# Hybrid decoder trunk on one NeuronCore: head 0 alone is normed and roped ahead of the second attention, the other heads in its first 13 steps, and the gate products are dealt anew

## Chip, core and metric

The kernel runs on one core of a Trainium2 chip. The metric is device time in microseconds (us) of one execution. The core's engines run programs of their own and meet at semaphores: PE (TensorE) does the matrix products, DVE (VectorE) the elementwise work and reductions, ACT (ScalarE) copies, rounding and functions, POOL (GpSimd) some elementwise work, SP (SyncE) issues nearly all transfers.

## What is computed

One layer of a trunk of width 1024 over 1024 positions. An input projection feeds three branches; their outputs are projected, multiplied by sigmoid gates and summed; an output projection and a convolutional gated FFN follow. The part that the change touches, from the reference:

```python
q = jnp.einsum('bsr,rhd->bshd', rms_norm(c_q, q_lat_norm_g), w_uq)       # 4 heads of 64 + 32
kv = jnp.einsum('bsr,rhd->bshd', rms_norm(c_kv, kv_lat_norm_g), w_ukv)
k_mla = jnp.concatenate([k_nope, k_rope], axis=-1)
q_mla = apply_rope_tail(rms_norm(q, mla_q_norm_g), cos, sin)
k_mla = apply_rope_tail(rms_norm(k_mla, mla_k_norm_g), cos, sin)
o_mla = causal_block_attention(q_mla, k_mla, v_mla).reshape(bsz, seq, MLA_WIDTH)
...
gates = jax.nn.sigmoid(gate_logits.reshape(bsz, seq, N_BRANCHES, D_MODEL))
projected = jnp.einsum('bsnw,nwd->bsnd', branches, w_branch)
merged = jnp.einsum('bsnd,bsnd->bsd', gates, projected)
```

`o_fox` is a second attention of the same causal form without a rotary part, and `o_s5` a state-space branch that ends in a Gelu and a gated product.

## The kernel before

**Order of the stages.** Input projection, latents and the first attention's operands (`stage_in`), the first attention (`stage_fox`, "FOX"), then `stage_mla`: projections from the latents, norm and rope, and the second attention ("MLA"); then S5, the combine of the branches with the gates, the output projection and the FFN. Each product in full precision is three passes over operands split into a rounded part (`hi`, by ACT) and a rest (`lo`, by DVE or POOL).

**Attention.** Both attentions run one class, `Attention`, for 4 heads of 8 blocks of 128 queries: 32 steps. A step is: scores into PSUM on PE; maximum of a row on DVE (`maximum`); exponential and row sum on ACT (`exponent`); reciprocal and scaling on DVE (`norm`); transposes of the probabilities on PE (`turn`); their split on ACT and DVE (`split_hi`, `split_lo`); products with the values on PE. q and k of a head are also transposed and split, in two halves of 4 tiles, during the head ahead of it; those of head 0 in front of step 0.

**Gate products as filler.** The gate logits are 24 units (128 rows of one branch's gate) of 48 matmuls. PE's program calls `fill.tensor(pe, n)` wherever it would have to wait, which issues the next n of these 1152 matmuls (L642). A unit has two halves of 24. When a half is done, ACT copies it out of its PSUM bank (L677) into one staging buffer and SP stores it to `scr_gate` (L624); the next half of the same bank must wait for that copy, the next copy for the store. The weights of a unit are loaded by SP (L615), split by ACT (L666) and POOL (L685). The tables set how many matmuls go where: `FOX_FILL` and `MLA_FILL` have a pair for each step (`ahead`: between the scores and the transposes; `behind`: ahead of the step's last transpose, or behind it where there is one alone), the `OPENING` pairs stand in front of step 0, the rest are counts of units.

**Norm and rope ahead of MLA.** DVE forms mean squares; POOL raises them to the power -1/2 (L1220, for each half of the positions); ACT splits the values (L1258), DVE their rests (L1363). Then DVE norms and ropes all four heads: for k, and then for q, two operations of 128x3072 (L1367, L1368: scale, gain) and six of 128x512 (L1371 to L1376: the rotation). Behind the last, semaphore `prep` lets PE transpose (L783). Beside this PE runs gate products.

**S5 and the tail.** PE runs 192 gate matmuls in its first phase, around small products, and 144 in its second, while DVE scans; then the y products (L1570 to L1572) wait for the scan (`s_rdy`), ACT applies the Gelu (L1503), and PE transposes y (L1581). SP's queue holds, in this order, the stores of the last units, a wait for all stores (`all_stored`), the GLU weights (L1464), and the combine's first loads (branch weights L2317, gates L2312), which wait for the last y product.

## Time and profile before

| | us |
|---|---|
| three runs: median (lowest, highest) | 1481.26 (1479.65, 1484.79) |
| the profiled execution | 1479.21 |
| its span, first to last instruction | 1477.3 |
| busy: PE, DVE, ACT, POOL | 1435.3, 1000.1, 652.2, 136.2 |
| FOX attention, from the trace | 173 to 330 |
| norm and rope ahead of MLA | 375 to 412 |
| MLA attention | 412 to 553 |
| S5, up to the last y product | 555 to 660 |
| combine and output projection, FFN | 660 to 1477 |

A run's time is the span and 1.9 us around it. Matmuls overlap in the array, so a row's duration is longer than the distance between two of them, and times of groups of matmuls are read from start to start. A wait is shown in square brackets ahead of the instruction that waited, with the instruction that released it.

### The profile page before, as it was taken

The page shows a single profiled execution, that of the slowest core. Times are in us where ns is not written, and L with a number is a line of the kernel's source. Part 1 is how long each engine was busy: PE and PEld are TensorE (multiplying, and loading weights), DVE is VectorE, ACT ScalarE, POOL GpSimd, SP SyncE. Part 2 cuts the span into 40 slices and gives each one's busy share as a digit, 9 for nine tenths or more (in the row PEclk, how much of TensorE's full clock was granted, in tenths as well). Part 3 has the DMA queues.
Part 4 walks back from the last instruction along what each step waited for, and adds up shares of the span by engine and source line. Part 5 has one row for each costly group of instructions (what it writes and reads, how often), then busy time and mean ns, then how long its engine had stood idle before and what let it go on. Part 6 is the DMA issues. An engine that isn't in the chain of part 4 may idle for free.

```text
span 1477.3 us, 18928 instructions
## 1 busy us (share of the span) xinstructions
PE 1435.3 (97%) x7090; PEld 1209.2 (82%) x7090; DVE 1000.1 (68%) x1393; ACT 652.2 (44%) x1061; POOL 136.2 (9%) x116
## 2 busy tenths in 40 slices
PE   7999999999989999998999999999999999999998
PEld 6999888888867887786788888888888888888887
DVE  5213556655866657757846778878877877679786
ACT  6230345545345542226523355555555554444332
POOL 1001610101411003102200000000000000000000
PEclk9999999999999999999999999999999999999999
DMA  7202021132221114226762312222222221891222
GB/s 254 70 1 89 29 72 36 58 115 69 72 54 41 46 37 115 52 92 219 233 219 87 98 44 86 87 86 86 86 86 77 81 86 59 323 387 58 86 78 79
DMA packets 130245, 148.93 MB, mean 101 GB/s; under 512 B 11178, under 2 KB 95069, under 8 KB 129885
## 3 DMA queue, kind: packets, MB, share of 16 engines
q1 hardware_dynamic: 129968, 147.68, 30.4%
q8 instruction: 56, 0.92, 0.3%
q14 instruction: 32, 0.26, 0.1%
q10 hardware_dynamic: 189, 0.08, 0.0%
HBM read 110.83 MB, written 36.31 MB: 100 GB/s over the span
## 4 chain that ended last, share of the span: by engine, by line
PE 52%; DVE 5%; issue 2%; ACT 1%; DMA 1%; POOL 1%; DVEq 0%; POOLq 0%; ACTq 0%; SPq 0%
PE ps L1954 28%; PE ps L2261 5%; PE ps L2262 5%; PE ps L2263 5%; PE ps L2833 2%; PE ps L2831 2%; PE ps L2832 2%; PE ps L642 2%; DMA plain_arena<-in_w_branch 1%; DVE plain_arena L2357 1%; POOL split_arena L2339 1%; PE ps L2863 0%; PE ps L2350 0%; DVE plain_arena L1094 0%; DVE plain_arena L2621 0%
## 5 line engine op out<-in xcount | busy, mean ns | idle before, releaser
L1954 PE MATMUL ps<-split_arena 128*128 128x512 f32 x1320 | 306.8, 389 | 0.0
L642 PE MATMUL ps<-split_arena 128*128 128x512 f32 x1152 | 289.6, 399 | 5.8 <-ACT plain_arena L677 3.0
L1954 PEld LDWEIGHTS ps<-split_arena 128*128 128x128 f32 x1320 | 247.4, 188 | 51.6 <-issue 0.3
L642 PEld LDWEIGHTS ps<-split_arena 128*128 128x128 f32 x1152 | 208.8, 188 | 47.5 <-issue 7.6
L2137 ACT ACTIVATE down_ops<-down_all 128x1024 fp32r<-128x1024 f32 x77 | 81.6, 1062 | 115.2 <-PE ps L2263 113.4
L1954 PE MATMUL ps<-up_b,split_arena 128*128 128x512 f32 x528 | 126.5, 389 | 0.0
L2156 DVE TENSOR_TENSOR down_ops<-down_all,down_ops 128x1024 fp32r<-128x1024 f32 x77 | 94.0, 1222 | 46.3 <-ACT down_ops L2137 46.1
L2261 PE MATMUL ps<-down_ops 128*128 128x512 f32 x308 | 119.9, 389 | 0.5 <-DVE down_ops L2156 0.5
L2262 PE MATMUL ps<-down_ops 128*128 128x512 f32 x308 | 119.8, 389 | 0.0
L2263 PE MATMUL ps<-down_ops 128*128 128x512 f32 x308 | 119.8, 389 | 0.0
L1954 PEld LDWEIGHTS ps<-up_b,split_arena 128*128 128x128 f32 x528 | 99.1, 188 | 20.6
L350 PE MATMUL ps<-split_arena 128*128 128x426 f32 (+1 forms) x256 | 93.2, 364 | 2.5 <-DVE split_arena L213 2.5
L685 POOL TENSOR_TENSOR split_arena<-plain_arena,split_arena 128x1024 fp32r<-128x1024 f32 x24 | 62.9, 2622 | 325.1 <-ACT split_arena L666 325.1
L351 PE MATMUL ps<-split_arena 128*128 128x426 f32 (+1 forms) x256 | 91.8, 359 | 0.0
L352 PE MATMUL ps<-split_arena 128*128 128x426 f32 (+1 forms) x256 | 91.6, 358 | 0.0
L957 DVE TENSOR_REDUCE stat<-ps 128x1 f32<-128x128 f32 (+3 forms) x64 | 48.3, 755 | 53.6 <-PE ps L799 53.5
L2350 PE MATMUL ps<-split_arena 128*128 128x512 f32 x288 | 68.6, 395 | 6.0 <-POOL split_arena L2339 2.8
L1882 DVE TENSOR_TENSOR split_arena<-up_s,split_arena 128x512 fp32r<-128x512 f32 x88 | 60.4, 687 | 18.3 <-ACT split_arena L1827 18.2
L2350 PEld LDWEIGHTS ps<-split_arena 128*128 128x128 f32 x288 | 53.3, 188 | 21.0 <-POOL split_arena L2339 7.9
L677 ACT ACTIVATE plain_arena<-ps 128x512 f32<-128x512 f32 x48 | 28.7, 598 | 92.9 <-DMA scr_gate<-plain_arena 46.9
L2261 PEld LDWEIGHTS ps<-down_ops 128*128 128x128 f32 x308 | 57.8, 188 | 12.9 <-DVE down_ops L2156 0.9
L2263 PEld LDWEIGHTS ps<-down_ops 128*128 128x128 f32 x308 | 57.8, 188 | 12.1
(360 smaller groups left out, 2473.0 us busy)
## 6 DMA issues: line engine op xcount, KB each, us to landing
plain_arena<-in_w_in SPq DMA_DIRECT2D x24, 512.0 KB, 4.2
scr_gate<-plain_arena SPq DMA_DIRECT2D x48, 256.0 KB, 2.0
plain_arena<-scr_gate SPq DMA_DIRECT2D x24, 512.0 KB, 4.4
plain_arena<-in_w_up SPq DMA_DIRECT2D x22, 512.0 KB, 5.1
up_raw<-in_w_up SPq DMA_DIRECT2D x22, 512.0 KB, 4.7
scr_act<-plain_arena SPq DMA_DIRECT2D x22, 512.0 KB, 2.7
down_all<-scr_act SPq DMA_DIRECT2D x18, 512.0 KB, 8.8
down_all<-in_w_down SPq DMA_DIRECT2D x18, 512.0 KB, 9.6
```

The costliest lines, as they stand in the source:

```text
L350: nc.tensor.matmul(o, hi, wh, start=(k == 0), stop=False)
L351: nc.tensor.matmul(o, hi, wl, start=False, stop=False)
L352: mm = nc.tensor.matmul(o, lo, wh, start=False, stop=(k == KD - 1))
L642: mm = nc.tensor.matmul(m.ps[:, self.banks[half], :], w[:, k, :], src[:, k, h * BANK:(h + 1) * BANK], start=(j == 0), stop=(j == self.PER_ ...
L685: self.m.nc.gpsimd.tensor_tensor(self.w_lo[u % 2], self.raw, f32(self.w_hi[u % 2]), ALU.subtract).then_inc(self.lo, 1)
L1954: mm = nc.tensor.matmul(o, self.w[j][w][:, k, :], self.h[j][k][h], start=(j in self.OPENS and k == 0 and n == 0), stop=(k == self.HK - 1 a ...
L2137: self.m.nc.scalar.activation(self.hi_of[n % 3], self.pair(n)[0], ACT.Copy).then_inc(self.hi, 1)
L2156: self.m.nc.vector.tensor_tensor(self.lo_of[n % 3], self.pair(n)[0], f32(self.hi_of[n % 3]), ALU.subtract).then_inc(self.lo, 1)
L2261: nc.tensor.matmul(o, a_hi[:, cut], b_hi, start=(k == 0 and j in self.OPENS), stop=False, skip_group_check=True)
L2262: nc.tensor.matmul(o, a_hi[:, cut], b_lo, start=False, stop=False, skip_group_check=True)
L2263: mm = nc.tensor.matmul(o, a_lo[:, cut], b_hi, start=False, stop=(k == HF - 1), skip_group_check=True)
L2350: mm = nc.tensor.matmul(proj_ps[u % 2][:, cut], w[:, k, :], src[:, 2 * n + k, cut], start=(k == 0 and w is hi and src is m.br_hi), stop=(k ...
```

## The change

**Norm and rope.** Ahead of MLA, DVE now handles head 0 alone, in two halves of 4 tiles, k and q each; `prep` counts the halves, and PE waits for 1 and for 2. A scale is one operation with the row factors and one with the gain of the rotary part; the gain of the first 64 columns moves into the splits of the transposed q and k (as FOX has it), for which two columns of gains are loaded in the prologue. Heads 1 to 3 are handled by `later(dve, s)`, at the end of steps 0, 1, 2 and 4 to 12: a scale (all 8 tiles) and a rope in turn, k ahead of q. PE's transposes of those heads wait for them (`rows_ready`). POOL's second power is cut in two, head 0's columns first, one weight split, then the other heads' columns. ACT touches the exponential early, behind the sines, and copies head 0's k first. The rests of two heads' values, the k rope of heads 1 to 3 and two copies of sine and cosine stand behind head 0's transposes' splits (`between`).

**Filler.** Ahead of MLA 36 matmuls in place of 153, with 16 and 4 as the opening in place of 6 and 9. MLA's steps get 304 in place of 240: 88 in the first head, 72 in each later one, where each had 60. FOX's sum stays, its table changes at the first two steps and at steps 5 to 7 of a head. S5 gets 216 in its first phase, 160 in its second ahead of the y products, and 8 behind them. ACT also copies a finished half right behind the filler `ahead`.

**Tail of S5.** SP loads the GLU weights ahead of the last unit's stores; the wait for all stores stands behind the last of these, ahead of the combine's loads. PE's wait for the last copy moves from ahead of the y transposes to behind them.

The core of the diff:

```diff
-FOX_FIRST, FOX_ATT, MLA_FIRST, MLA_PREP, MLA_ATT, S5_FIRST, S5_SECOND = 1, 6, 1, 4, 5, 4, 3
+FOX_FIRST, FOX_ATT, MLA_FIRST, MLA_PREP, MLA_ATT, S5_UNITS = 1, 6, 1, 2, 6, 8
+S5_FIRST_HALVES = 9
 FOX_UNITS = FOX_FIRST + FOX_ATT
 MLA_UNITS = MLA_FIRST + MLA_PREP + MLA_ATT
-S5_UNITS = S5_FIRST + S5_SECOND
 assert FOX_UNITS + MLA_UNITS + S5_UNITS == 3 * KD
 HALF_UNIT = GateFill.PER_HALF
 UNIT = 2 * HALF_UNIT
-FOX_OPENING, MLA_OPENING = (14, 4), (6, 9)
-
-
-FOX_FILL = ([(0, 15), (0, 15), (2, 10), (0, 12), (0, 12), (0, 12), (6, 6), (4, 8)] +
-            [(0, 8), (0, 8), (2, 6), (0, 8), (0, 8), (0, 8), (8, 4), (6, 6)] * (H - 1))
-MLA_FILL = ([(0, 7), (0, 7), (2, 4), (0, 4), (0, 8), (0, 8), (6, 2), (4, 8)] +
-            [(0, 6), (0, 6), (2, 6), (0, 8), (0, 8), (0, 8), (6, 2), (4, 4)]) * (H // 2)
-assert sum(FOX_OPENING) + sum(map(sum, FOX_FILL)) == FOX_UNITS * UNIT and sum(map(sum, MLA_FILL)) == MLA_ATT * UNIT
+FOX_OPENING, MLA_OPENING = (14, 4), (16, 4)
+
+
+LATER_HEADS = [(0, 8), (0, 8), (2, 6), (0, 8), (0, 8), (0, 4), (4, 6), (8, 10)] * (H - 1)
+FIRST_HEAD = [(2, 10), (0, 12), (0, 12), (0, 6), (6, 6), (8, 10)]
+FOX_FILL = [(10, 5), (4, 11)] + FIRST_HEAD + LATER_HEADS
+MLA_FILL = [(8, 0), (4, 4)] + FIRST_HEAD + LATER_HEADS
+MLA_BEFORE = UNIT // 2
+MLA_BEHIND = (MLA_PREP + MLA_ATT) * UNIT - MLA_BEFORE - sum(MLA_OPENING) - sum(map(sum, MLA_FILL))
+assert sum(FOX_OPENING) + sum(map(sum, FOX_FILL)) == FOX_UNITS * UNIT
...
     def ready(pe, half):
-        if half == 0:
-            pe.wait_ge(prep, 1)
+        pe.wait_ge(prep, half + 1)
+
+    def rows_ready(pe, what, h):
+        pe.wait_ge(rows, 2 * h - (1 if what == "q" else 0))
...
+    def later(dve, s):
+        if s not in LATER:
+            return
+        h, which, turned = LATER[s]
+        if turned:
+            rope(which, h, slice(0, TT), kept_rope[:, 0], kept_rope[:, 1], [kept_tmp[:, i] for i in range(2)]).then_inc(rows, 1)
+        else:
+            dve.wait_ge(rstd_done, 3)
+            scale(which, h, None)
...
+            pool.wait_ge(ms_done, 2)
+            by_head, power = (a.rearrange("p (c h) -> p c h", h=H) for a in (m.stat[:, 32:64], expo))
+            nc.gpsimd.tensor_tensor(by_head[:, :, 0:1], by_head[:, :, 0:1], power[:, :, 0:1], ALU.pow).then_inc(rstd_done, 1)
+            fill.gpsimd(pool, 1)
+            nc.gpsimd.tensor_tensor(by_head[:, :, 1:H], by_head[:, :, 1:H], power[:, :, 1:H], ALU.pow).then_inc(rstd_done, 1)
+            fill.gpsimd(pool, MLA_UNITS - 3)
...
+            for half in range(2):
+                tiles = slice(PAIRS * half, PAIRS * (half + 1))
+                for which in range(2):
+                    scale(which, 0, half)
+                    last = rope(which, 0, tiles, sin[:, tiles], cos[:, tiles], first_tmp)
+                    step(last) if which == 0 else last.then_inc(prep, 1)
+
+            def between(dve):
+                for h in range(2, H):
+                    values_lo(dve, h)
+                step(V.tensor_copy(k[:, :, 1:H, NOPE:QK], kr.unsqueeze(2).to_broadcast([P, TT, H - 1, ROPE])))
+                step(V.tensor_copy(kept_rope[:, 0], sin))
+                step(V.tensor_copy(kept_rope[:, 1], cos))
+                dve.wait_ge(k_out, 2)
+            att.vector(dve, between)
...
-        fill.sync(sp, S5_SECOND)
-        fill.all_stored(sp)
+        fill.sync(sp, S5_UNITS - S5_FIRST_HALVES // 2 - 1)
         sp.wait_ge(s["s_rdy"], 1)
         sp.dma_start(w_glu, m.ins["s5_w_glu"][0].rearrange("(k p) n -> p k n", p=P)).then_inc(s["glu_in"], 16)
+        fill.sync(sp, 1)
+        fill.all_stored(sp)
...
+        fill.tensor(pe, S5_LAST)
         pe.wait_ge(s["y_cp"], 4)
-        pe.wait_ge(fill.out, 6 * KD)
```

DVE's row ahead of MLA, before (`split_arena` holds split operands, `plain_arena` the rest, `stat` the row factors, `rowg` the gains; the last row is the split of head 0's transposed q):

```order
L1363 TENSOR_TENSOR split_arena<-plain_arena,split_arena 128x8x64 [waits mla_v_hi,dve_step] x3
L1367 TENSOR_TENSOR mla_sq<-plain_arena,stat 128x3072 [waits mla_rstd,mla_sincos,dve_step]
L1368 TENSOR_TENSOR plain_arena<-mla_sq,rowg 128x3072 [waits dve_step]
L1371 TENSOR_TENSOR plain_arena<-plain_arena 128x512 [waits dve_step]
L1372 TENSOR_TENSOR plain_arena<-plain_arena 128x512 [waits dve_step]
L1373 TENSOR_TENSOR plain_arena<-plain_arena 128x32x16 [waits dve_step]
L1374 TENSOR_TENSOR plain_arena<-plain_arena 128x32x16 [waits dve_step]
L1375 TENSOR_TENSOR plain_arena<-plain_arena 128x32x16 [waits dve_step]
L1376 TENSOR_TENSOR plain_arena<-plain_arena 128x32x16 [waits dve_step]
...
L1375 TENSOR_TENSOR plain_arena<-plain_arena 128x32x16 [waits dve_step]
L1376 TENSOR_TENSOR plain_arena<-plain_arena 128x32x16 [waits dve_step]
L975 TENSOR_TENSOR split_arena<-ps,split_arena 96x512 [waits mlaa_hi]
```

And now, from the same place:

```order
L1400 TENSOR_TENSOR split_arena<-plain_arena,split_arena 128x8x64 [waits mla_v_hi,dve_step] x2
L1174 TENSOR_TENSOR plain_arena<-plain_arena,stat 128x4x96 [waits mla_sincos,mla_q_out,mla_rstd,mla_k_out,dve_step]
L1176 TENSOR_TENSOR plain_arena<-plain_arena,rowg 128x4x32 [waits dve_step]
L1182 TENSOR_TENSOR plain_arena<-plain_arena 128x64 [waits dve_step]
L1183 TENSOR_TENSOR plain_arena<-plain_arena 128x64 [waits dve_step]
L1184 TENSOR_TENSOR plain_arena<-plain_arena 128x4x16 [waits dve_step]
L1185 TENSOR_TENSOR plain_arena<-plain_arena 128x4x16 [waits dve_step]
L1186 TENSOR_TENSOR plain_arena<-plain_arena 128x4x16 [waits dve_step]
L1187 TENSOR_TENSOR plain_arena<-plain_arena 128x4x16 [waits dve_step]
L1174 TENSOR_TENSOR plain_arena<-plain_arena,stat 128x4x96 [waits dve_step]
...
L1187 TENSOR_TENSOR plain_arena<-plain_arena 128x4x16 [waits dve_step]
L981 SCALAR_TENSOR_TENSOR split_arena<-ps,colv,split_arena 96x512 [waits mlaa_hi]
L981 SCALAR_TENSOR_TENSOR mla_kt<-ps,colv,mla_kt 96x512 [waits mlaa_hi]
```

Nine of the ten large operations of k stand in the first list, and as many follow for q; in their place are four groups of eight small ones.

DVE's row in steps 0 to 2 of MLA, now (`statb` holds the attention's row numbers, L966 is the maximum, L972 and L974 reciprocal and scaling of the probabilities, L984 their split):

```order
L974 TENSOR_SCALAR plain_arena<-plain_arena,statb 128x128 [waits mlaa_recip]
L966 TENSOR_REDUCE statb<-ps 128x1 [waits mlaa_exp,mlaa_scores]
L1174 TENSOR_TENSOR plain_arena<-plain_arena,stat 128x8x96 [waits mla_rstd]
L1176 TENSOR_TENSOR plain_arena<-plain_arena,rowg 128x8x32 [waits dve_step]
L972 RECIPROCAL statb<-statb 128x1 [waits mlaa_exp,dve_step]
L974 TENSOR_SCALAR plain_arena<-plain_arena,statb 128x256 [waits mlaa_recip]
L984 TENSOR_TENSOR mla_pt_60<-ps,mla_pt_59 128x128 [waits mlaa_hi]
L966 TENSOR_REDUCE statb<-ps 128x1 [waits mlaa_exp,mlaa_scores]
L1182 TENSOR_TENSOR mla_rope<-plain_arena,mla_rope 128x128
L1183 TENSOR_TENSOR mla_rope<-plain_arena,mla_rope 128x128 [waits dve_step]
L1184 TENSOR_TENSOR plain_arena<-plain_arena,mla_rope 128x8x16 [waits dve_step]
L1185 TENSOR_TENSOR plain_arena<-plain_arena,mla_rope 128x8x16 [waits dve_step]
```

The scale of head 1's k (L1174, L1176) and the first operations of its rope (from L1182) stand between a maximum and the reciprocal that follows it.

PE's row at the start of MLA, before (L642 gate products, L783 transposes of q and k, L797 and L799 scores and mask):

```order
L642 MATMUL ps<-split_arena 128x512 [waits gate_out,gate_lo]
L642 MATMUL ps<-split_arena 128x512 x8
L783 MATMUL ps<-ident,plain_arena 96x128 [waits mla_prep]
L783 MATMUL ps<-ident,plain_arena 96x128 x7
L642 MATMUL ps<-split_arena 128x512 x6
L797 MATMUL ps<-mla_kt,split_arena 128x128 [waits mlaa_lo]
L797 MATMUL ps<-mla_kt,split_arena 128x128 x2
L799 MATMUL ps<-maskb,identb 128x128
L797 MATMUL ps<-mla_kt,split_arena 128x256 [waits mlaa_lo]
L797 MATMUL ps<-mla_kt,split_arena 128x256 x2
L799 MATMUL ps<-maskb,identb 128x128
L642 MATMUL ps<-split_arena 128x512 x9
```

And now (L644, L791, L805 and L807 are the same lines):

```order
L644 MATMUL ps<-split_arena 128x512 [waits gate_out,gate_lo]
L644 MATMUL ps<-split_arena 128x512 x11
L791 MATMUL ps<-ident,plain_arena 96x128 [waits mla_prep]
L791 MATMUL ps<-ident,plain_arena 96x128 x7
L644 MATMUL ps<-split_arena 128x512 x12
L644 MATMUL ps<-split_arena 128x512 [waits gate_out,gate_lo]
L644 MATMUL ps<-split_arena 128x512 x3
L805 MATMUL ps<-mla_kt,split_arena 128x128 [waits mlaa_lo]
L805 MATMUL ps<-mla_kt,split_arena 128x128 x2
L807 MATMUL ps<-maskb,identb 128x128
L805 MATMUL ps<-mla_kt,split_arena 128x256 [waits mlaa_lo]
```

The gate products ahead of the transposes become 36 in all, and 16 stand between the transposes and the scores, where 6 did.

SP's row at the end of S5, before (`in_s_w_glu` the GLU weights, `in_w_branch` the branch weights):

```order
L615 DMA plain_arena<-in_w_in 128x8x128 [waits gate_lo]
L624 DMA scr_gate<-plain_arena 128x512 [waits gate_out] x6
L1464 DMA plain_arena<-in_s_w_glu 128x2x256 [waits s5_s_rdy,gate_stored]
L2317 DMA plain_arena<-in_w_branch 128x2x128 [waits s5_y_ps]
L2312 DMA plain_arena<-scr_gate 128x1024
```

And now:

```order
L617 DMA plain_arena<-in_w_in 128x8x128 [waits gate_lo]
L626 DMA scr_gate<-plain_arena 128x512 [waits gate_out] x4
L1528 DMA plain_arena<-in_s_w_glu 128x2x256 [waits s5_s_rdy]
L626 DMA scr_gate<-plain_arena 128x512 [waits gate_out] x2
L2386 DMA plain_arena<-in_w_branch 128x2x128 [waits s5_y_ps,gate_stored]
L2381 DMA plain_arena<-scr_gate 128x1024
```

The GLU weights pass the last two stores, and the wait for all stores (`gate_stored`) moves from them to the branch weights.

## Rows read from the trace of the kernel before

**Rows 1.** The page: its first line, and the busy time by engine.

```profile
span 1477.3 us, 18928 instructions
...
PE 1435.3 (97%) x7090; PEld 1209.2 (82%) x7090; DVE 1000.1 (68%) x1393; ACT 652.2 (44%) x1061; POOL 136.2 (9%) x116
```

**Rows 2.** PE's waits, whole span: line, releaser, us in total, times, longest.

```profile
PE ps L342 <- DMA vecs<-in_s_b_glu: 7.8, 1, 7.8
...
PE ps L778 <- DVE plain_arena L965: 3.3, 2, 2.0
...
PE ps L642 <- ACT plain_arena L677: 3.0, 6, 0.6
...
PE ps L783 <- DVE plain_arena L1376: 2.1, 1, 2.1
...
PE ps L783 <- DVE mla_pt L975: 1.9, 1, 1.9
...
PE ps L797 <- ACT plain_arena L895: 1.7, 1, 1.7
...
PE ps L778 <- DVE mla_kt L975: 1.5, 3, 0.5
...
PE ps L1540 <- DVE plain_arena L1679: 0.9, 1, 0.9
...
PE ps L642 <- POOL split_arena L685: 0.8, 1, 0.8
...
PE ps L1581 <- ACT plain_arena L1503: 0.7, 1, 0.7
```

**Rows 3.** Steps 0 to 12 of MLA: busy us by engine, granted clock.

```profile
core 0: us, PE busy (x) PEld busy (x) DVE busy (x) ACT busy (x) POOL busy (x), PEclk, DMA share, GB/s
...
418.90:471.28 52.38, 48.93 (x295) 41.10 (x293) 32.83 (x68) 28.30 (x63) 4.79 (x2) 1.00 0.16 44
```

**Rows 4.** PE's timeline ahead of MLA: start, us, line, output, inputs, count.

```profile
374.84 5.61 PE L642 MATMUL ps<-split_arena 128*128 128x512 f32 x24
380.69 29.48 PE L642 MATMUL ps<-split_arena 128*128 128x512 f32 x129 [0.24 <-ACT plain_arena L677]
```

**Rows 5.** PE's timeline in FOX, steps 0 and 6 of head 0.

```profile
182.81 0.33 PE L778 MATMUL ps<-ident,plain_arena 128*128 128x128 f32 x1 [2.00 <-DVE plain_arena L965]
...
211.86 1.61 PE L642 MATMUL ps<-split_arena 128*128 128x512 f32 x6 [0.56 <-ACT plain_arena L677]
```

**Rows 6.** ACT's timeline: MLA's first exponential, and the last gate copy.

```profile
418.81 1.28 ACT L895 ACT_TABLE_LOAD   x1
...
649.46 0.60 ACT L677 ACTIVATE plain_arena<-ps 128x512 f32<-128x512 f32 x1 [4.84 <-PE ps L642]
```

**Rows 7.** DVE's groups by form: a small operation with two inputs.

```profile
L1615 DVE TENSOR_TENSOR plain_arena<-stat,plain_arena 128x72 f32<-128x72 f32 x1 | 0.2, 234 | 0.0
```

**Rows 8.** DVE's timeline ahead of MLA.

```profile
378.64 2.87 DVE L1363 TENSOR_TENSOR split_arena<-plain_arena,split_arena 128x512 fp32r<-128x512 f32 x4 [0.31 <-ACT split_arena L1258]
...
405.84 2.77 DVE L1371 TENSOR_TENSOR plain_arena<-plain_arena 128x512 f32<-128x512 f32 x1
...
408.64 0.69 DVE L1372 TENSOR_TENSOR plain_arena<-plain_arena 128x512 f32<-128x512 f32 x1
```

**Rows 9.** POOL's timeline ahead of MLA: the power, and a weight split.

```profile
377.81 5.81 POOL L1220 TENSOR_TENSOR stat<-stat,plain_arena 128x32 f32<-128x32 f32 x1 [4.18 <-DVE stat L1345]
...
405.47 2.59 POOL L685 TENSOR_TENSOR split_arena<-plain_arena,split_arena 128x1024 fp32r<-128x1024 f32 x1 [7.00 <-ACT split_arena L666]
```

**Rows 10.** POOL's groups: the power of 128x8, in FOX's preparation.

```profile
L333 POOL TENSOR_TENSOR statb<-stat,plain_arena 128x8 f32<-128x8 f32 x8 | 15.4, 1920 | 37.6 <-DVE stat L500 37.6
```

**Rows 11.** DVE's longest wait by line in steps 0 to 12 of MLA.

```profile
DVE stat L957 <- PE ps L799: 10.8, 9, 1.9
```

**Rows 12.** SP's queue at the end of S5.

```profile
652.10 0.39 SPq L1464 DMA_DIRECT2D plain_arena<-in_s_w_glu  x1
...
660.17 0.38 SPq L2317 DMA_DIRECT2D plain_arena<-in_w_branch  x1
```

**Rows 13.** PE's timeline: the combine's first products.

```profile
663.68 3.02 PE L2350 MATMUL ps<-split_arena 128*128 128x512 f32 x12 [0.89 <-POOL split_arena L2339]
```

More of the change, by code:

```diff
@@ L720, with __init__ @@
 class Attention:
-    def __init__(self, m, tag, kd, q_of, k_of, vv, q_t, k_t, p_buf, pt, osum, branch, ready, fill, opening, table, gain=None, v_ready=None):
+    def __init__(self, m, tag, kd, q_of, k_of, vv, q_t, k_t, p_buf, pt, osum, branch, ready, fill, opening, table, gain=None, v_ready=None, numbers=None, rows_ready=None, later=None):
         self.m, self.kd, self.q_of, self.k_of, self.vv, self.q_t, self.k_t = m, kd, q_of, k_of, vv, q_t, k_t
@@ L780, in turn @@
             what, h, half = x
+            if h and self.rows_ready:
+                self.rows_ready(pe, what, h)
             src = self.q_of if what == "q" else self.k_of
@@ L1016, in vector @@
                 self.out_lo(dve, s // 4 - 1)
+            if self.later:
+                self.later(dve, s)
         g = ATT_STEPS // 4 - 1
@@ L1116, in stage_mla @@
     k = cols(m.F, 7168, TT, H, QK)
-    sq = cols(m.plain_in_r("mla_sq", W0 + 4 * T, 3 * T), 0, TT * H, QK)
+    kept = m.plain_in_r("mla_rope", W0 + 6 * T, 512)
+    kept_rope, kept_tmp = (cols(kept, 256 * i, 2, TT, ROPE // 2) for i in range(2))
     ang, sin, cos, turns, t1 = (cols(m.F, 5376 + i * 128, TT, ROPE // 2) for i in range(5))
@@ L1120, in stage_mla @@
     pos_f, inv_freq = cols(m.F, 6528, TT), cols(m.F, 6536, ROPE // 2)
-    tmp = [cols(m.F, 15360 + i * 512, TT, H, ROPE // 2) for i in range(2)]
+    first_tmp = [cols(m.F, 15360 + i * 64, PAIRS, ROPE // 2) for i in range(2)]
     q_t = [block(i) for i in (4, 5)]
@@ new lines, in rows_ready, with scale @@
+    def rows_ready(pe, what, h):
+        pe.wait_ge(rows, 2 * h - (1 if what == "q" else 0))
+    def scale(which, h, half):
+        V, step = nc.vector, m.dve_step
+        a, g = ((k, gk), (q, gq))[which]
+        if half is None:
+            x, r = a[:, :, h, :].rearrange("p (f t) d -> p f t d", f=2), rstd[:, :, which, :, h].unsqueeze(3).to_broadcast([P, 2, PAIRS, QK])
+            tiles = slice(0, TT)
+        else:
+            tiles = slice(PAIRS * half, PAIRS * (half + 1))
+            x, r = a[:, tiles, h, :], rstd[:, half, which, :, h].unsqueeze(2).to_broadcast([P, PAIRS, QK])
+        step(V.tensor_tensor(x, x, r, ALU.mult))
+        x = a[:, tiles, h, NOPE:QK]
+        step(V.tensor_tensor(x, x, g[:, NOPE:QK].unsqueeze(1).to_broadcast([P, x.shape[1], ROPE]), ALU.mult))
@@ new lines, in rope @@
+    def rope(which, h, tiles, sn, cs, tmp):
+        V, step = nc.vector, m.dve_step
+        a = (k, q)[which]
+        x1, x2 = a[:, tiles, h, NOPE:NOPE + ROPE // 2], a[:, tiles, h, NOPE + ROPE // 2:QK]
+        step(V.tensor_tensor(tmp[0], x1, sn, ALU.mult))
+        step(V.tensor_tensor(tmp[1], x2, sn, ALU.mult))
+        step(V.tensor_tensor(x1, x1, cs, ALU.mult))
+        step(V.tensor_tensor(x2, x2, cs, ALU.mult))
+        step(V.tensor_tensor(x1, x1, tmp[1], ALU.subtract))
+        return V.tensor_tensor(x2, x2, tmp[0], ALU.add)
@@ L1302, in _ @@
                 mm.then_inc(kv_prod, 1)
-            fill.tensor(pe, MLA_PREP * UNIT - UNIT // 2 - sum(MLA_OPENING))
+            fill.tensor(pe, MLA_BEHIND)
             att.tensor(pe)
@@ L1353, in _ @@
             dve.wait_ge(kv_out, TT)
-            step(V.tensor_copy(k[:, :, :, NOPE:QK], kr.unsqueeze(2).to_broadcast([P, TT, H, ROPE])))
+            step(V.tensor_copy(k[:, :, 0, NOPE:QK], kr))
+            for h in range(2):
+                values_lo(dve, h)
             dve.wait_ge(k_out, 1)
             dve.wait_ge(q_out, TT)
-            halves = [a.rearrange("p (f t) h d -> p f (t h) d", f=2) for a in (k, q)]
-            sq_halves = sq.rearrange("p (f c) d -> p f c d", f=2)
-            flat = [a.rearrange("p t h d -> p (t h) d") for a in (k, q)]
```

76 lines of the change are left out of this document (40 added, 36 removed).

## The prediction

> **What bounds the kernel now.** I read the page's first part, then the table of TensorE's waits, then timelines of the stretches that the change touches. TensorE is busy 1435.3 of a span of 1477.3 us, so 42.0 us of waiting is all that any re-dealing can win [rows 1]. The change removes no matmul, and the granted clock is 1.00 in the stretch where VectorE's work is moved to [rows 3]; only waits can move. The table of waits shows what lies in reach: 3.3 us for normed probabilities (L965), 3.0 for gate copies (L677), 2.1 for the norm and rope ahead of the second attention (L1376), 1.9 and 1.5 for split transposes (L975), 1.7 for an exponential (L895), 0.9, 0.8 and 0.7 in S5 [rows 2]: together 15.9 us, of which the change touches most.
>
> What fills TensorE while others work are the gate products. One of them streams in (380.69 - 374.84 - 0.24) / 24 = 0.234 us [rows 4], called 0.23 below. From 374.84 on TensorE runs 153 of them, 0.24 us of waiting between, and still waits 2.1 us behind them for VectorE's norm and rope of all four heads [rows 2, 4].
>
> **The first attention's table.** Two kinds of wait are met. One wait of 2.00 stands at the transpose of the first step [rows 5]: no filler lies between scores and that transpose before; now 10 matmuls, 2.3 us, do, so it goes. Four waits of 0.56 (the row shown is one of them; with 0.24 and 0.50 elsewhere they make the 3.0) stand where a new half of a gate unit begins at the head of step 6 of each head, right behind the half that must first be copied from the same bank [rows 2, 5]. Now the half begins behind the transposes of that step, and the copy is issued right after the filler ahead of them. Two transposes of four take about the copy's 0.60 us [rows 6], so I keep 0.4 us for one that stays: 2.00 + 4 x 0.56 - 0.4 = **-3.8 us**. Bounds: -4.6 (a small wait of 0.4 on a split goes too) and -2.0 (only the first goes).
>
> **Ahead of the second attention.** VectorE now norms and ropes head 0 alone, in two halves of a scale of 384 elements, one of 128, and six of 64, for k and q. One of 72 elements took 0.23 us, one of 512 0.69 [rows 7, 8]; between them 384 take 0.56 and 128 0.29. With 0.03 us between two, one of k or q costs 0.59 + 0.32 + 6 x 0.255 = 2.45 us, a half 4.9. It may begin when POOL's power is done: that of 128x32 ran from 377.81 for 5.81 us; one of 128x8 took 1.92 [rows 9, 10], so 379.7 instead of 383.6. Half 0 is then done at 384.7, half 1 at 389.6. The low splits of the transposed q and k (512 elements, 0.69 each) stand behind both halves on VectorE, and the scores wait for them: 391.1.
>
> The weight split of the next gate unit falls into this stretch. Where POOL's split ran from 405.47, VectorE's operation begun at 405.84 took 2.77 us; the same form took 0.69 behind it: 2.08 more [rows 8, 9]. One such collision I count, so the scores start at 393.2. TensorE's own work until then is 36 + 16 matmuls and eight transposes in place of 153 + 6: from 374.84 it is done at 388.0, so it stands idle 5.2 us, where it stood 2.4 before: **+2.8**. Bounds: +0.7 without the collision; +2.8 with it.
>
> By the Trainium skill, "SBUF — State Buffer", section "Who interferes with whom", a VectorE instruction with two SBUF inputs and a GpSimd instruction that reads SBUF exclude each other for whole instructions; on the splits the trace agrees (2.77 for 0.69).
>
> **The first 13 steps.** Twelve pieces move into them: six scales (768 and 256 elements, 0.96 + 0.43 + 0.06 = 1.45 us) and six ropes (six of 128, 6 x 0.32 = 1.93): 6 x 3.38 = 20.3 us. VectorE is busy 32.83 of 52.38 us there, and TensorE 48.93 [rows 3]. Steps 0 to 12 also get 32 matmuls more, 7.4 us. So TensorE's work is 48.93 + 7.4 = 56.3 and VectorE's 32.8 + 20.3 = 53.1: 94%, no bound in the sum, but little slack for a late one. A piece stands behind the maximum of the next step and ahead of the reciprocal that waits for ScalarE's exponential: some of each lies in VectorE's own wait. Before, 1.7 (for an exponential, ahead of which ScalarE loads a table in 1.28 us), 3.3 - 2.0 = 1.3 and one of 0.5 were waited there: 3.5 [rows 2, 6]. The table load now comes early, so the 1.7 goes. Following the first steps by these durations, I get waits of 0.85, 0.25, 0.75 and 0.55 at steps 0, 2, 4 and 6 and 0.8 at step 12, and 1.5 for two weight splits that fall on it (2.08 each, part of it covered by filler): 4.7, **+1.2**. Bounds: -1.1 if the pieces lie wholly in VectorE's waits (the 2.4 at steps 0 to 6 remain), and +13 if VectorE keeps its 19.5 us of idle time beside 20.3 more of work (32.8 + 20.3 + 19.5 = 72.6 against 59.8). I take a value near the lower one: 10.8 of the idle time, in nine waits, are for scores [rows 11], which come at TensorE's pace, so work put there takes that time up and does not add to it.
>
> **The rest of the second attention.** Its waits are 1.9 and twice 0.5, for splits of transposed probabilities and keys [rows 2]. The table puts 8 and 10 matmuls, 4 and 4 before, at the last step of a later head, so most is covered, 1.0 stays: **-1.9**, between -2.9 and 0.
>
> **S5.** 24 more matmuls (5.6 us) lie ahead of the transposes that waited 0.9 for VectorE, and the weights that came 0.8 late are ordered another way [rows 2]: **-1.7**; bound 0. VectorE's scan, which the y products wait for, is not among the waits, and gets 160 matmuls of cover for 144.
>
> **The tail of S5.** The last 8 matmuls now come behind the y products. They cover the 0.7 for the Gelu [rows 2]. But the last half is then copied and stored behind them, and SP holds the first load of the branch weights until the store has landed. Before, that copy began at 649.46 and the store had landed when SP went on at 652.10: 0.60 and 2.0 us; the branch load left at 660.17, with the last y product, and TensorE's first product of the combine waited for it 3.5 us later (663.68) [rows 6, 12, 13]. Now the y products end 1.9 us sooner by the matmuls moved, the 8 end at the old place, and copy and store add 0.6 + 2.0: the load leaves **+2.7** later. What follows is a chain of loads and splits, so nothing hides it. Bound: 0, if TensorE waits for other things there.
>
> The two new columns of gains and their two VectorE operations lie in the prologue, where TensorE waits 7.8 us for another transfer [rows 2]: nothing.
>
> **Sum**: -3.8 + 2.8 + 1.2 - 1.9 - 1.7 + 2.7 = -0.7. The profiled execution took 1479.21 us, so 1478.5; the median of the runs, 1481.26, lies 2.05 above it, so **1480.6**. The bound of 0.3%, about what a measurement of this kernel can tell from no change, is 4.4 us here.
>
> **Rivals.** *Faster*: the pieces fit into VectorE's waits (-1.1), the split misses the prep (+0.7), and half of the tail's +2.7 is lost in the waits that are there: -3.8 + 0.7 - 1.1 - 1.9 - 1.7 + 1.3 = -6.5, 1474.8. For it: VectorE idles 19.5 of 52.38 us. Against: these gaps lie mostly where a score is awaited, not where a piece stands.
>
> *Slower*: VectorE becomes the bound of steps 0 to 12. At 94%, four weight splits on pieces that have two SBUF inputs, at 2.08 each, are not made up again: 8.3 + 1.0 in place of 1.2 gives +7.4, 1488.7. For it: the 94%. Against: POOL makes only two splits in those 52 us before [rows 3]. It decides from the point where those steps wait 6.3 us longer than before.
>
> *A power blocks VectorE too*: POOL's last power, 24 of 32 columns, 5.81 x 24 / 32 = 4.4 us by the row, lies beside head 0's work; if it blocked as a split does, the scores start as much later: -0.7 + 4.4 = +3.7, 1485.0. Against: VectorE ran four operations with two inputs from 378.64 in 2.87 us while a power ran [rows 8, 9]. Beside it: the Trainium skill's page on SBUF, same section, has such a VectorE instruction contend with any GpSimd instruction that reads SBUF, which would give this time; this row does not agree.
>
> *It moves nothing*: the waits only change their places (the new borders cost the first attention what the old did): -0.7 + 3.8 = +3.1, 1484.4.
>
> **How the numbers follow.** Forecast 0.40, faster 0.29, slower 0.20, power 0.05, moved 0.06. The last two and most of the forecast lie within 0.3%: same 0.47, faster 0.31, slower 0.22. The likeliest one's own range is 1477 to 1485; with the rivals 1472.5 (the low bounds of all terms but the first, -8.8) to 1489.
>
> **What would show it.** In the changed trace: no waits of 2.00 and 0.56 in the first attention; head 0's scaling begins by 380, the scores near 393 with 4 to 6 us of idle time ahead of them; VectorE over 50 us busy in steps 0 to 12, waits there of 4 to 6 us; no 0.9 ahead of the S5 transposes; the branch load about 2.7 us behind the old distance from the y products. I am wrong if VectorE's pieces push the reciprocals in every step, or if the branch load is not what the combine waits for.

## The result, and the profile after

The changed kernel took **1490.84 us** (median of 5 runs, 1489.92 to 1492.16), the kernel before 1481.59 in the same comparison: a ratio of 1.0055, 95% interval 1.0041 to 1.0070. It is slower, clear of the bound of 0.3%, and beyond the range of the forecast (1489.0). Its profiled execution has a span of 1488.5 us, 11.2 more than before.

The first line of the page of the changed kernel, and its busy times:

```profile
span 1488.5 us, 19021 instructions
...
PE 1440.9 (97%) x7090; PEld 1212.5 (81%) x7090; DVE 1003.9 (67%) x1462; ACT 653.9 (44%) x1063; POOL 134.7 (9%) x117
```

Against [rows 1] TensorE has the same 7090 instructions, and yet is busy 5.6 us longer; it also waits 5.6 us longer. The first of the two is the surprise. TensorE's waits in the changed kernel (columns as in [rows 2]; lines moved by 2 to 69):

```profile
PE ps L2419 <- POOL split_arena L2408: 7.7, 4, 4.6
PE ps L791 <- DVE mla_pt L984: 3.9, 4, 1.6
PE ps L805 <- DVE mla_kt L981: 3.6, 1, 3.6
...
PE ps L784 <- DVE mla_pt L984: 2.2, 3, 1.3
PE ps L644 <- ACT plain_arena L679: 2.2, 4, 0.8
...
PE ps L784 <- DVE plain_arena L974: 2.0, 1, 2.0
PE ps L791 <- DVE fox_pt L984: 1.6, 2, 1.0
...
PE ps L784 <- DVE fox_pt L984: 1.3, 1, 1.3
```

Of the waits of before, those for L1376, L895, L1679, L685 and L1503 are gone or under 1 us. New are 3.6 us ahead of the second attention's first scores (L805, forecast), 4.6 at the combine's first product (L2419, the store's part of it forecast), and waits for normed and split probabilities (L974, L984), 11.0 us in all where there were 5.2 (L965, L975 with `mla_pt`), which were forecast only in part.

Why is TensorE busier with the same work? Its timeline at the opening of the second attention:

```profile
383.48 1.08 PE L791 MATMUL ps<-ident,plain_arena 128*96 128x128 f32 x8 [0.79 <-DVE plain_arena L1187]
384.31 3.90 PE L644 MATMUL ps<-split_arena 128*128 128x512 f32 x16
391.85 0.87 PE L805 MATMUL ps<-mla_kt,split_arena 96*128 96x128 f32 x3 [3.64 <-DVE mla_kt L981]
```

and the same stretch in windows of 2 us (stretch, us, TensorE's busy time with its matmuls in brackets, granted clock as a share of 2.4 GHz, share and GB/s of the transfers):

```profile
390.00:392.00 2.00, 0.15 (x1) 0.98 0.00 1
392.00:394.00 2.00, 2.00 (x9) 0.50 0.00 0
394.00:396.00 2.00, 2.00 (x8) 0.50 0.00 0
396.00:398.00 2.00, 2.00 (x9) 0.50 0.00 0
398.00:400.00 2.00, 2.00 (x9) 0.81 0.33 127
```

The granted clock falls to 1.2 GHz as TensorE comes out of 3.64 us of idle time, and stays there for some 6.8 us. At the combine it happens again, some 0.7 us ahead of the end of an idle time of 4.59 us:

```profile
672.56 5.46 PE L2419 MATMUL ps<-split_arena 128*128 128x512 f32 x12 [4.59 <-POOL split_arena L2408]
677.82 7.44 PE L1659 MATMUL ps<-plain_arena 128*128 128x512 f32 x16
```

```profile
670.00:672.00 2.00, 0.00 (x0) 0.95 0.95 272
672.00:674.00 2.00, 1.44 (x4) 0.50 1.06 311
674.00:676.00 2.00, 2.00 (x6) 0.50 0.89 326
676.00:678.00 2.00, 2.00 (x6) 0.50 1.02 390
678.00:680.00 2.00, 2.00 (x6) 0.84 1.03 419
```

The first 12 combine products take 5.46 us, where [rows 13] has 3.02. By the Trainium skill, "TensorE: Matmul & The Clock Gate", section "HAM oscillation — how this bites in real kernels", an idle gap between bursts puts the array back to half clock, the next burst starts cold, and the cost is half the throttled time. The trace agrees that the clock falls; the two stretches of about 6.8 us at 1.2 GHz would by that cost 3.4 us each, an estimate by that page. The run with added matmuls below measures 2.6 and 2.8, and the measurement decides. Two such stretches make a mean clock of about 0.995 over the execution, and all five executions of the changed kernel had 0.994 or 0.995.

Where the 11.2 us arise, from the starts of the same instruction in both profiles, less 0.232 us for each gate matmul by which the stretches differ (the steps end where [rows 3] ends them, at the scores of step 14, behind step 12's transposes):

| stretch of TensorE | forecast | measured |
|---|---|---|
| up to the first attention | 0 | -0.6 |
| first attention, up to the filler ahead of the second (173.10 to 374.84; 172.52 to 373.73) | -3.8 | -0.5 |
| up to the first scores (414.94; 391.85) | +2.8 | +2.8 |
| steps 0 to 12 (to 471.28; 461.02) | +1.2 | +6.6 |
| rest of the second attention (S5 begins at 555.48; 553.05) | -1.9 | +0.4 |
| S5, up to the y products (649.26; 653.51) | -1.7 | -2.6 |
| y products to the combine's first product (663.68; 672.56) | +2.7 | +2.8 |
| combine, first 12 products and GLU product (673.00; 684.70) | 0 | +2.8 |
| the rest | 0 | -0.5 |

### The profile page after: what moved, and what is told of

It is laid out like the page before. It is cut to its first block, busy times and chain, and to the rows that moved or that the text cites. A ratio compares the mean times of both kernels' runs of the same rounds, so it can differ in the third digit from the quotient of the medians.

```text
span 1488.5 us, 19021 instructions
## 1 busy us (share of the span) xinstructions
PE 1440.9 (97%) x7090; PEld 1212.5 (81%) x7090; DVE 1003.9 (67%) x1462; ACT 653.9 (44%) x1063; POOL 134.7 (9%) x117
## 4 chain that ended last, share of the span: by engine, by line
PE 57%; DVE 3%; issue 1%; ACT 1%; DMA 0%; POOL 0%; DVEq 0%; ACTq 0%
PE ps L2023 28%; PE ps L644 6%; PE ps L2330 5%; PE ps L2332 5%; PE ps L2331 5%; PE ps L2902 2%; PE ps L2900 2%; PE ps L2901 2%; PE ps L2419 1%; DVE plain_arena L2426 1%; PE ps L2932 0%; DVE plain_arena L2690 0%; PE ps L1659 0%; ACT plain_arena L2402 0%; PE ps L1619 0%
## 5 line engine op out<-in xcount | busy, mean ns | idle before, releaser
L644 PE MATMUL ps<-split_arena 128*128 128x512 f32 x1152 | 291.4, 400 | 4.3 <-ACT plain_arena L679 2.2
L644 PEld LDWEIGHTS ps<-split_arena 128*128 128x128 f32 x1152 | 209.4, 189 | 45.0 <-issue 6.0
L2419 PE MATMUL ps<-split_arena 128*128 128x512 f32 x288 | 70.9, 404 | 9.4 <-POOL split_arena L2408 7.7
L2419 PEld LDWEIGHTS ps<-split_arena 128*128 128x128 f32 x288 | 55.0, 194 | 24.7 <-issue 7.0
L2330 PEld LDWEIGHTS ps<-down_ops 128*128 128x128 f32 x308 | 57.8, 188 | 12.9 <-DVE down_ops L2225 0.9
L2331 PEld LDWEIGHTS ps<-down_ops 128*128 128x128 f32 x308 | 57.8, 188 | 12.1
L2332 PEld LDWEIGHTS ps<-down_ops 128*128 128x128 f32 x308 | 57.8, 188 | 12.0
L1896 ACT ACTIVATE split_arena<-up_s 128x512 fp32r<-128x512 f32 x88 | 54.7, 624 | 25.2 <-DVE up_s L1960 10.3
```

The source lines that it names most:

```text
L644: mm = nc.tensor.matmul(m.ps[:, self.banks[half], :], w[:, k, :], src[:, k, h * BANK:(h + 1) * BANK], start=(j == 0), stop=(j == self.PER_ ...
L2330: nc.tensor.matmul(o, a_hi[:, cut], b_hi, start=(k == 0 and j in self.OPENS), stop=False, skip_group_check=True)
L2331: nc.tensor.matmul(o, a_hi[:, cut], b_lo, start=False, stop=False, skip_group_check=True)
L2332: mm = nc.tensor.matmul(o, a_lo[:, cut], b_hi, start=False, stop=(k == HF - 1), skip_group_check=True)
L2419: mm = nc.tensor.matmul(proj_ps[u % 2][:, cut], w[:, k, :], src[:, 2 * n + k, cut], start=(k == 0 and w is hi and src is m.br_hi), stop=(k ...
```

## Experiments

In the first eight runs the kernel before took medians of 1481.96 and 1482.27 us beside them, in the last three 1481.73.

**The clock by itself.** Added matmuls keep TensorE at work where it idles longest:

```diff
         self.fill.tensor(pe, self.opening[0])
+        if self.later:
+            for _ in range(14):
+                nc.tensor.matmul(ps[:, 0, :], m.h_hi[:, 0, 0:P], m.h_hi[:, 0, 0:BANK], start=True, stop=True)
...
         pe.wait_ge(fill.out, 6 * KD)
+        for _ in range(18):
+            nc.tensor.matmul(ps[:, 0, :], m.h_hi[:, 0, 0:P], m.h_hi[:, 0, 0:BANK], start=True, stop=True)
         between(pe)
```

> The changed kernel with matmuls that compute nothing used added where TensorE idles longest: 14 between the opening's filler and the first scores of the second attention, 18 ahead of the combine's first product, into a PSUM bank that is overwritten next. No wait of another engine is changed. Theory (the idle time itself was foreseen, what was not is that the clock falls to 1.2 GHz behind it, for 6.6 us near 392 and 6.8 us near 672): both slow stretches vanish, the scores and the combine's first product start where they did, and the time falls by 3.3 + 2.4 = 5.7 us, to about 1485.1. Rival (the slow stretches cost nothing, since TensorE is not what is waited for there): the clock stays at 1.00 and the time at 1490.8 or above.

Measured: 1487.47 (ratio 1.0039, 1.0027 to 1.0052), 3.4 us less with 32 matmuls more. TensorE's timeline of this kernel at the first scores and around the combine:

```profile
391.65 0.55 PE L805 MATMUL ps<-mla_kt,split_arena 96*128 96x128 f32 x3 [0.31 <-DVE mla_kt L984]
...
397.58 0.27 PE L784 MATMUL ps<-ident,plain_arena 128*128 128x128 f32 x1
...
669.78 3.06 PE L2424 MATMUL ps<-split_arena 128*128 128x512 f32 x12 [0.41 <-POOL split_arena L2413]
672.67 7.03 PE L1664 MATMUL ps<-plain_arena 128*128 128x512 f32 x16
679.14 3.30 PE L2424 MATMUL ps<-split_arena 128*128 128x512 f32 x12
684.51 15.50 PE L2424 MATMUL ps<-split_arena 128*128 128x512 f32 x60 [2.08 <-DVE plain_arena L2431]
```

The scores start at 391.65, nearly where they did in the changed kernel (391.85), and from them to the first transpose of probabilities TensorE needs 5.93 us where it needed 8.49: 2.6 us were the clock's. From the combine's first product to the GLU product (L1664) it needs 2.89 for 5.26, 2.4 less; to the next group of combine products, where the clock of the changed kernel is back, 9.36 for 12.14: 2.8. But a wait of 2.08 follows (1.36 in the changed kernel), and the clock falls there (0.67 from 684 to 688): the 60 products behind it take 15.50 us, 13.88 in the changed kernel. The longer wait and the fall give 2.3 back. The mechanism is shown; the gain was smaller than expected because the next wait has its own fall.

**The tail.** One number undone, and then another order on SP alone:

```diff
-    S5_SECOND, S5_LAST = 2 * S5_UNITS * HALF_UNIT - S5_FIRST_HALVES * HALF_UNIT, 8
+    S5_SECOND, S5_LAST = 2 * S5_UNITS * HALF_UNIT - S5_FIRST_HALVES * HALF_UNIT, 0
```

> The changed kernel with one number undone: all 168 gate matmuls of the second S5 phase ahead of the y products, none behind them (S5_LAST 0 for 8). Theory (the last half's copy and store, which the first branch load now waits for, open a wait of 4.59 us at the combine's first product, and TensorE's clock falls to half behind it): that wait goes back below 1 us, the granted clock stays at 1.00 from 660 to 690, and the time falls by 2.8 for the wait and 2.4 for the slow stretch, to about 1485.6 us. Rival (the combine's loads are late because they collide with each other, not because of the store): the wait stays above 3 us and the time above 1489.

Measured: 1486.75 (1.0025, 1.0015 to 1.0036), 4.1 us less. The wait at the combine's first product is 1.13 us and the clock there 1.00; a later one of 2.19 comes, with a fall.

```diff
-        fill.sync(sp, 1)
-        fill.all_stored(sp)
+        fill.sync(sp, 1, halves=1)
+        sp.wait_ge(fill.stored, 32 * fill.count - 16)
...
             for u in range(READY):
                 load_raw(sp, 0, u)
                 load_gate(sp, 0, u)
+            m.gate_fill.store(sp, 3 * KD - 1, 1)
...
             sp.wait_ge(s5_done["yt_ps"], 4)
+            m.gate_fill.all_stored(sp)
```

> The changed kernel, in which SP issues the combine's first four loads ahead of the store of the very last gate half, and waits for all stores only ahead of the output weights; TensorE's order is not touched, the last 8 matmuls stay behind the y products. Theory (the store in front of the load makes the wait of 4.59 us, and the wait the slow stretch behind it): the load leaves with the last y product again, 4.5 us sooner, the wait falls under 1 us and the clock stays at 1.00 from 660 to 680; as the run with the tail undone gained 4.1 us and met a later wait of 2.2 us, about 5 us are gained: 1485.8. Rival (the combine's next loads keep their time whatever the first one does): at most 2 us, 1488.8.

Measured: 1484.33 (1.0009, 0.9995 to 1.0023), 6.5 us less: the largest gain of one edit, and no longer to be told from the kernel before. SP's rows, of the changed kernel and then of this one:

```profile
650.70 16.51 SPq L626 DMA_DIRECT2D scr_gate<-plain_arena  x2
668.90 0.39 SPq L2386 DMA_DIRECT2D plain_arena<-in_w_branch  x1
```

```profile
665.75 0.39 SPq L2389 DMA_DIRECT2D plain_arena<-in_w_branch  x1
...
668.16 0.34 SPq L629 DMA_DIRECT2D scr_gate<-plain_arena  x1
```

The load stood behind the last store; the store can wait, the load can't. TensorE then waits 0.60 where it waited 4.59. The later wait is 1.91 here, and the clock falls behind that one too:

```profile
684.00:686.00 2.00, 1.67 (x6) 0.79 0.99 369
686.00:688.00 2.00, 2.00 (x6) 0.50 0.81 303
688.00:690.00 2.00, 2.00 (x9) 0.85 0.03 12
```

**The first attention's table.** First the old table in the changed kernel, then a third one:

```diff
-FOX_FILL = [(10, 5), (4, 11)] + FIRST_HEAD + LATER_HEADS
+FOX_FILL = ([(0, 15), (0, 15), (2, 10), (0, 12), (0, 12), (0, 12), (6, 6), (4, 8)] +
+            [(0, 8), (0, 8), (2, 6), (0, 8), (0, 8), (0, 8), (8, 4), (6, 6)] * (H - 1))
```

> The changed kernel with the first attention's table as it was before. Theory (the new table removes waits of 2.00 and four of 0.56 and puts 0.78, 1.00, 0.62 and 1.26 in their place): the old waits are back, and the time is about 0.6 us longer, 1491.4. Rival (the new table is worth the 3.8 us that were forecast, and the loss lies elsewhere): 1494.6.

Measured: 1490.73, no difference: as a whole the new table is worth nothing that these four executions show. (In the profile of this run the clock falls behind the first step's wait of 2.02: 0.50 from 184 to 186.) What it does can be read from TensorE's waits in the first attention of the changed kernel:

```profile
190.19 0.70 PE L644 MATMUL ps<-split_arena 128*128 128x512 f32 x2 [0.78 <-ACT plain_arena L679]
...
245.51 0.63 PE L791 MATMUL ps<-ident,plain_arena 128*66 128x128 f32 x4 [1.00 <-DVE fox_pt L984]
...
280.92 0.63 PE L791 MATMUL ps<-ident,plain_arena 128*66 128x128 f32 x4 [0.62 <-DVE fox_pt L984]
315.74 0.63 PE L784 MATMUL ps<-ident,plain_arena 128*128 128x128 f32 x4 [1.26 <-DVE fox_pt L984]
```

2.00 and four times 0.56 went [rows 5]; 0.78, 1.00, 0.62 and 1.26 came.

```diff
-LATER_HEADS = [(0, 8), (0, 8), (2, 6), (0, 8), (0, 8), (0, 4), (4, 6), (8, 10)] * (H - 1)
+LATER_HEADS = [(0, 8), (0, 8), (2, 6), (0, 8), (0, 8), (0, 6), (2, 10), (6, 8)] * (H - 1)
-FOX_FILL = [(10, 5), (4, 11)] + FIRST_HEAD + LATER_HEADS
+FOX_FILL = [(10, 5), (4, 11), (0, 12)] + FIRST_HEAD[1:] + LATER_HEADS
```

> The changed kernel with other tables for the later heads of both attentions: steps 5 to 7 get (0, 6), (2, 10), (6, 8) in place of (0, 4), (4, 6), (8, 10), and step 2 of the first attention (0, 12) in place of (2, 10). Theory (the forecast gain of the first attention went into waits for split probabilities behind the thin filler of step 5, 2.9 us in the first attention and 2.9 in the later heads of the second, and 0.78 at step 2): half of the former and the latter go, 3.5 us in all: 1487.3. Rival (VectorE's chain of a step sets that time, and filler only moves the wait): 1490 or more.

Measured: 1490.98 (1.0058), no gain. With two filler matmuls moved from `ahead` of step 6 to step 5 the waits shown are longer, not shorter: 1.42 (244.83) for 1.00 and 1.04 (280.22) for 0.62; 1.26 stays. The rival holds. From the first filler of step 5 to the transposes of step 6 it is 3.73 us in the changed kernel (241.78 to 245.51) and in this one (241.10 to 244.83), with 8 filler matmuls in that stretch in both, however they are dealt: VectorE's splits set that time. Before the change 16 matmuls lay there, so the change left the splits uncovered.

**VectorE's pieces.** All but one operation of each scale and rope left out of the steps:

```diff
         if turned:
-            rope(which, h, slice(0, TT), kept_rope[:, 0], kept_rope[:, 1], [kept_tmp[:, i] for i in range(2)]).then_inc(rows, 1)
+            x2 = (k, q)[which][:, :, h, NOPE + ROPE // 2:QK]
+            nc.vector.tensor_tensor(x2, x2, kept_rope[:, 1], ALU.mult).then_inc(rows, 1)
         else:
             dve.wait_ge(rstd_done, 3)
-            scale(which, h, None)
```

> The changed kernel without the norm and rope of heads 1 to 3: of each of the 6 scale-and-rope pairs of the first 13 steps only one operation of 128 elements stays (it leaves that part of the computation out). Theory (VectorE's moved pieces make the waits for split and normed probabilities in those steps): of 6.8 us of waits there some 4.3 go, 1486.5. Rival (the waits are those of a table with less filler at step 5 and of the fallen clock): under 1 us is gained, 1490 or more.

Measured: 1486.52 (1.0031, 1.0019 to 1.0042), 4.3 us less, as the theory has it: the pieces cost 4.3 us, and the clock fell there all the same. In the profiles, from the first scores to the end of step 12, TensorE takes 64.32 us (392.07 to 456.39) where it took 69.17: 4.9. Most of that is to be seen at the three weight splits that POOL makes in those steps. POOL's row of one of them in the changed kernel, and VectorE's rows beside it:

```profile
454.19 2.37 POOL L687 TENSOR_TENSOR split_arena<-plain_arena,split_arena 128x1024 fp32r<-128x1024 f32 x1 [21.95 <-ACT split_arena L668]
```

```profile
453.24 0.95 DVE L1174 TENSOR_TENSOR plain_arena<-plain_arena,stat 128x768 f32<-128x768 f32 x1
454.22 2.62 DVE L1176 TENSOR_TENSOR plain_arena<-plain_arena,rowg 128x256 f32<-128x256 f32 x1
456.88 0.16 DVE L972 RECIPROCAL statb<-statb 128x1 f32<-128x1 f32 x1
457.07 0.55 DVE L974 TENSOR_SCALAR plain_arena<-plain_arena,statb 128x640 f32<-128x640 f32 x1
```

```profile
457.68 0.66 PE L784 MATMUL ps<-ident,plain_arena 128*128 128x128 f32 x4 [2.02 <-DVE plain_arena L974]
```

The gain of the rotary part takes 2.62 us for its 0.42, the reciprocal and the scaling stand behind it, and TensorE's transposes of step 12 wait 2.02 for them. All three splits of these steps meet a piece: 2.50 at 406.64, 2.38 at 430.01, 2.62 here; behind the first two TensorE waits 0.72 and 0.73 for split probabilities (410.47, 434.76).

**The opening.** VectorE's order, and then filler moved there:

```diff
                 for which in range(2):
+                    if half and which:
+                        for f in att.first_fills(0):
+                            att.split_lo(dve, f)
                     scale(which, 0, half)
```

> The changed kernel with the order of one row changed on VectorE: the two low splits of head 0's first half stand ahead of the norm and rope of q's second half, no longer behind it. Theory (the 3.64 us ahead of the first scores are VectorE's order, and the clock falls behind them): they fall to about 1.3, some 1 us comes back at the transposes of the second half, the clock no longer falls near 392 (worth 2.5 us by the run with added matmuls): 3.8 us gained, 1487.0. Rival (the idle time only moves behind the scores, and the clock falls there): 1490 or more.

Measured: 1489.59 (1.0048), 1.3 us less, not clear of the spread (its five executions took 1488.95 to 1491.74). The wait ahead of the scores falls to 1.12, and two scores later one of 2.27 comes, for the exponential (its maximum stands behind the rest of VectorE's preparation); the clock falls behind it, 0.80 from 392 to 400. The rival was nearer.

The next run has the order of loads of the run at 1484.33 as well:

```diff
-FOX_OPENING, MLA_OPENING = (14, 4), (16, 4)
+FOX_OPENING, MLA_OPENING = (14, 4), (28, 4)
-MLA_FILL = [(8, 0), (4, 4)] + FIRST_HEAD + LATER_HEADS
+MLA_FILL = [(4, 0), (4, 4), (2, 6), (0, 8), (0, 12), (0, 6), (6, 6), (8, 10)] + LATER_HEADS
```

> The changed kernel with the combine's loads ahead of the last store (the run that took 1484.3), and 12 gate matmuls moved from the first head's steps of the second attention into the opening: (28, 4) for (16, 4), and (4, 0), (4, 4), (2, 6), (0, 8), (0, 12), (0, 6), (6, 6), (8, 10) for that head. Theory (filler in front of the first scores covers the 3.64 us and keeps the clock): the wait falls to 0.9, the clock stays at 1.00 near 392, some of the 2.8 us come back as waits in the steps that lose filler: 1481.3. Rival (VectorE's pieces make those steps so long that all of it comes back there): 1484.

Measured: 1483.93 (1.0010, 0.9999 to 1.0021), 0.4 less than without it, no difference. The scores wait 0.81 for 3.6, the clock holds 1.00 from 392 to 400; but the transposes of steps 0 to 2 wait 0.50 and 1.82 for normed probabilities, a gate half 0.92 for its copy, and the clock falls behind the 1.82 instead (0.59 from 406 to 408). The rival holds: VectorE sets the time of these steps.

**All three edits together** (order of loads, order of splits, the third table):

> The three changes of the last three runs together. Theory (they act at different places): their sum, 5 + 3.8 + 3.5 = 12.3 us off the changed kernel, 1478.5, some 3 us below the kernel before. Rival (what is gained is given back by a fallen clock elsewhere or by the combine's later loads): 1482 or more, no better than before.

Measured: 1484.82 (1.0015, 1.0004 to 1.0025), no better than the order of loads alone. The theory falls: of the three, only that edit's gain is to be seen.

**What of the change is good by itself.** In the kernel before, with all heads normed ahead of the attention and no filler moved, the gain of the first 64 columns goes into the splits, and the exponential's table is loaded early; the second run adds two pairs of the first attention's table:

```diff
-                step(V.tensor_tensor(sq_halves, halves[n], rstd[n], ALU.mult))
-                step(V.tensor_tensor(flat[n], sq, g.unsqueeze(1).to_broadcast([P, TT * H, QK]), ALU.mult))
+                step(V.tensor_tensor(halves[n], halves[n], rstd[n], ALU.mult))
+                turned = flat[n][:, :, NOPE:QK]
+                step(V.tensor_tensor(turned, turned, g[:, NOPE:QK].unsqueeze(1).to_broadcast([P, TT * H, ROPE]), ALU.mult))
...
                     nc.scalar.activation(cos, turns, ACT.Sin).then_inc(rope_done, 1)
+                    nc.scalar.activation(m.statb[:, 8:9], gq[:, 0:1], ACT.Exp, scale=0.0)
```

> The kernel before with two small parts of the change alone: the gains of the first 64 columns go into the splits (the gain operation of 128x3072, 3.36 us for each of k and q, becomes one of 128x1024, 1.22), and the exponential's table is loaded early. All four heads stay ahead of the second attention, no table of filler is touched. Theory (the change's loss is the moved pieces and the idle time that the fallen clock multiplies, not its shorter preparation): VectorE's row ahead of the attention is 4.3 us shorter, the waits of 2.1 (L1376) and 1.7 (the exponential) go, and the kernel is 3.8 us faster than before, 1478.2. Rival (VectorE's row of the first steps takes the place of both): at most 1 us, 1481 or more.

```diff
-FOX_FILL = ([(0, 15), (0, 15), (2, 10), (0, 12), (0, 12), (0, 12), (6, 6), (4, 8)] +
+FOX_FILL = ([(10, 5), (4, 11), (2, 10), (0, 12), (0, 12), (0, 12), (6, 6), (4, 8)] +
```

> The same with the first two pairs of the first attention's table as the change has them, (10, 5) and (4, 11), the rest of the table as before. Theory (the wait of 2.00 goes, one of 0.78 at step 2 comes): 1.2 us faster than the last, 1477.0. Rival (VectorE's chain sets those steps): no difference to it.

Measured: 1480.10 (0.9985, 0.9975 to 0.9996), and 1477.96 (0.9969, 0.9958 to 0.9979). The second beats both kernels, by 3.8 us and by 12.9. TensorE's rows ahead of the second attention, in the first of the two:

```profile
409.63 1.04 PE L785 MATMUL ps<-ident,plain_arena 128*96 128x128 f32 x8
...
416.82 0.76 PE L799 MATMUL ps<-mla_kt,split_arena 96*128 96x384 f32 x3 [0.25 <-ACT plain_arena L897]
419.13 0.33 PE L780 MATMUL ps<-ident,plain_arena 128*128 128x128 f32 x1 [1.48 <-DVE plain_arena L967]
```

The 2.1 ahead of the transposes is gone and the 1.7 for the exponential is 0.25 [rows 2], 3.6 together; of that 1.6 are measured at the median, between the theory and the rival. Its profile shows a wait of 0.39 for the first split (0.17 before), 0.2 more ahead of this transpose, and three slow stretches that the profile before does not have (0.50 from 420 to 422 and from 478 to 480, and one at 556, below). How far this execution is typical, one profile can't settle. The early steps of the first attention gave 2.1 in place of 1.2; since the whole table gave nothing in the changed kernel, its rows for steps 5 to 7 seem to take that gain back.

## Why the prediction was wrong, step by step

- **The first attention, -3.8**: failed, measured -0.5. The waits named did go. What I left out is that the same table cuts the filler between step 5's scores and step 6's transposes from 16 to 8 matmuls in each later head, and that this filler had covered VectorE's splits; the rival "it moves nothing" was this, and I gave it 0.06.
- **Ahead of the second attention, +2.8**: held to the tenth, collision included: VectorE's operation met by the split took 2.46 us for 0.23 (384.25). The power that I gave a chance of 0.05 did not block: POOL's 128x24 ran 4.17 us from 386.58 beside operations of 0.23 us. (VectorE's large operations in the kernel before were eight each for k and q, not ten.)
- **Steps 0 to 12, +1.2**: failed, +6.6. 2.6 of it is the clock, which I had nowhere in the sum: I read 1.00 in [rows 3] as a property of the kernel, and not of one execution with short waits. The pieces were mis-sized: they cost 4.9 (the run without them), where my sum gave them 2.3 (+1.2 against the -1.1 of pieces that cost nothing); three splits met them, not two, and step 12 waits 2.02 where I had 0.8. Clock and pieces apart, these steps gain 0.9, near that -1.1. "VectorE becomes the bound" is right as far as these waits; without the clock the steps are 4.0 longer, short of the 6.3 from which I let that rival decide.
- **The rest of the second attention, -1.9**: failed, +0.4. The waits named (1.9 and two of 0.5) are gone, but the same table brings the waits of the first attention here too (0.99, 0.62, 1.26, and two of 0.19): 3.3 us for 2.9.
- **S5, -1.7**: -2.6, better by 0.9. The transposes' 0.9 and the weights' 0.8 are gone as forecast; the other 0.9 lies in no wait of the list. About 0.6 of it is in the measure: the 160 matmuls of the second phase start 0.228 us apart, not 0.232.
- **The tail, +2.7**: +2.8 up to the combine's first product. That it then costs 2.8 more, by the clock, was again missed.

So the sum missed by 11.9 us: 5.4 the clock (2.6 and 2.8), 3.3 the first attention, 2.8 the first 13 steps without the clock, 2.3 the rest of the second attention, less 1.9 for S5, the end of the kernel and the stretch ahead of the first attention. Three of the four rivals had the right sign, the nearest of them (1488.7, VectorE as the bound of the first steps) for a reason that holds only in part; no case had the clock.
